# Expert rows added into one row per token by an accumulating indirect DMA, and the residual sum kept in the output

## The chip, the cores and the metric

The kernel runs on one core of one Trainium2 chip. The metric is device time in microseconds (us), the median of three runs. All arithmetic on TensorE is float32 split into a high and a low float32r part. Lower is better.

## The reference, cut to what matters

One layer of a hybrid backbone over 2048 tokens of width 1024 (and 256 context tokens). The token mixing (retention and a state-space part) ends in `y`; what this case touches comes behind it.

```python
x = x + g1 * rmsnorm(y, norm_post_mix)            # residual of the mixing
h = rmsnorm(x, norm_pre_ffn) * (1.0 + sc2) + sh2
out = hier_moe(h, ...)                            # 32 experts, each token goes to two
x = x + g2 * rmsnorm(out, norm_post_ffn)

# hier_moe: group by argmax of 4 logits, then top 2 of its 8 experts
w_top = softmax(top_v) * gate_g[:, None]          # two weights per token
# slots sorted by expert, each expert padded to blocks of 128 rows
hid = silu(xb @ w_gate[e]) * (xb @ w_up[e])       # 128 x 512
yb  = hid @ w_down[e]                             # 128 x 1024
out = zeros.at[slot_tok].add(yb * slot_w[:, None])
```

Each of the 2048 tokens has two expert rows, 4096 rows in all. They fill 48 blocks of 128 slots here (6144 slots), so a third of the slots are padding.

## The kernel before, in words

Stages run one after another, each as a block in which every engine (SP, GpSimd as POOL, TensorE as PE, ScalarE as ACT, VectorE as DVE) has its own stream and waits on semaphores: `modulation`, `projection`, `convolution`, `states`, `mixing`, `residual`, `experts`, `combine`. The change touches the last three.

`residual` (L1512) goes over 16 tiles of 128 tokens. PE makes the output projection, ACT and POOL the norm's root, DVE forms `x1 = x + g1*norm(y)`, which ACT's queue stores to the DRAM tensor `x1` (L1763); then the second norm `h2` is stored too (L1785). DVE's `choose` and `place` find the two experts and the slot of each token; `wtop` keeps its two weights in SBUF (L1840, L1841). POOL first fills the DRAM table `ids` (one entry per slot: token, destination row) with padding entries (token 0, destination `SKIP`, L1655 to L1661), and then scatters 128 entries for each of the two choices of a tile into it (L1680). SP loads the tiles two ahead and, at the fourth, prefetches the weights of expert 0 (6 MB, L1901 and L1904).

`experts` (L1907) goes over 32 experts in a loop of registers, and over the blocks of each: one to several. An expert's last block also prepares the next one's weights (`high` on ACT, L2127, and `low` on DVE, L2171, in three thirds, each behind a load by SP, which waits until the third's buffer is free). For block b:

- POOL (`load`, L2028): `advance` waits until the scatter before it has landed, and moves the destination rows on by two small copies (L2014, L2017). It waits until PE has transposed the x of block b-1, loads `ids` of block b (L2033), waits for it, issues the gather of 128 rows of `h2` into `e_x` (L2002), waits for y of block b-2 and issues its scatter into `ys` (L2026). Only one scatter, one `ids` buffer and one `e_x` buffer exist.
- PE: gate and up products in two halves (L2081, L2082, L2085), then the transpose of half of the hidden rows (L2069), of the next block's x (`turn_x`, L2062) and of the other half, then the down product (L2100).
- ACT and DVE: SiLU (L2132), the product `hid` (L2177), high and low parts of `hT` (L2139, L2182) and of the next x (L2120, L2164), and half of y each (L2147, L2189).

`ys` has 2 x 2048 rows: choice k of token t is written to row k*2048 + t. Slots of padding gather token 0, and their scatter row lies out of bounds, so the DMA skips it.

`combine` (L2200) goes over the 16 tiles with three buffers. SP loads two rows of `ys` per token and one of `x1`; DVE forms w0*y0 + w1*y1 (L2262, L2264); ACT squares and sums (L2251); POOL takes the root (L306, L308); DVE multiplies by it and adds `x1` (L2269, L2272); ACT's queue stores the result (L2245). A tile's first DVE step waits for the store of three tiles before.

Of the kernel before, what the change touches and what calls it, by code (L numbers as in the profile page):

```python
# [27 lines left out]
P = 128  # L28
# [21 lines left out]
SKIP = 1 << 20  # L50
EPS = 1e-6
# [98 lines left out]
def routing_globals_of(kit):  # L150
# [10 lines left out]
        "wtop": kit.sb("wtop", [P, 2, NL]),  # L161
# [1350 lines left out]
def residual(nc, kit, io, g, dram):  # L1512
# [3 lines left out]
    with ExitStack() as st:  # L1516
# [21 lines left out]
        token = kit.sb("o_token", [P, NL, 2, 2], I32, stack=st)  # L1538
        none = kit.sb("o_none", [P, NE * STRIDE // P, 2], I32, stack=st)
# [24 lines left out]
        o_in = kit.landing("o_const_in", dmas=2)  # L1564
        ruled = kit.counter("o_const_ready", 8)
        ids_init = kit.landing("o_ids_init")
        ids_out = kit.landing("o_ids_out", dmas=2)
        zeroed = kit.counter("o_zeroed", 5)
# [51 lines left out]
        def _(sp):  # L1620
# [33 lines left out]
        def _(pool):  # L1654
            nc.gpsimd.memset(none[:, :, 0], 0).then_inc(zeroed.sem, 1)  # L1655
            nc.gpsimd.memset(none[:, :, 1], SKIP).then_inc(zeroed.sem, 1)
# [4 lines left out]
            pool.dma_start(dram["ids"].rearrange("(p n) o -> p (n o)", p=P), none[:].rearrange("p n o -> p (n o)")).then_inc(ids_init.sem(0), 16)  # L1661
# [3 lines left out]
            for k in range(2):  # L1665
                nc.gpsimd.tensor_scalar(token[:, :, k, 0], row[:], 0, None, ALU.add).then_inc(ruled.sem, 1)
                nc.gpsimd.tensor_scalar(token[:, :, k, 1], row[:], k * SEQ, None, ALU.add).then_inc(ruled.sem, 1)
# [17 lines left out]
            pool.wait_ge(ids_out.sem(0), ids_out.at(NL - 1))  # L1685

# [63 lines left out]
        def _(act):  # L1750
            def body(t, use, s):
# [7 lines left out]
                if there(t - 1):  # L1759
# [3 lines left out]
                    act.dma_start(tile_of(dram["x1"], t - 1), x1[:, 1 - s]).then_inc(x1_out.sem(1 - s), 16)  # L1763
# [28 lines left out]
        def _(dve):  # L1792
# [40 lines left out]
            def place(r):  # L1833
# [6 lines left out]
                link(V.reciprocal(g["wtop"][:, 0, r:r + 1], dn[:]))  # L1840
                link(V.tensor_tensor(g["wtop"][:, 1, r:r + 1], g["wtop"][:, 0, r:r + 1], ex[:, s], ALU.mult))  # L1841
# [65 lines left out]
def experts(nc, kit, io, g, dram):  # L1907
# [7 lines left out]
    with ExitStack() as st:  # L1915
# [3 lines left out]
        ids = kit.sb("e_ids", [P, 2], I32, stack=st)  # L1919
# [17 lines left out]
        none = kit.counter("e_rows_none", 3)  # L1937
# [438 lines left out]
```

## Time and profile before

| | us |
|---|---|
| median of three runs | 2709.36 (2709.01 to 2710.21) |
| the profiled execution | 2709.29 |
| its span, first to last instruction | 2707.6 |

| Stage, us from the span's start | what it is |
|---|---|
| 1366 to 1671 | residual |
| 1671 to 2607 | experts, 48 blocks |
| 2607 to 2707.6 | combine, 16 tiles |

Over the span PE is busy 85%, DVE 52%, ACT 41%, POOL 24%. The profile counts 408.16 MB read from HBM and 110.43 MB written. A busy time is the sum of an engine's instructions; issuing a plain DMA is not counted in it. An "idle before" in brackets names what released the instruction. A granted clock of 1.0 is full speed of TensorE (2.4 GHz), 0.5 is half.

### The profile page before, as it was taken

The numbers are of one execution on the slowest core, as the hardware profiler recorded it, in microseconds if no ns is written. First come the engines' busy times: TensorE is split into PE (matmuls) and PEld (weight loads), VectorE is DVE, ScalarE is ACT, GpSimd is POOL, SyncE is SP. The second block draws the span as 40 slices with busy tenths as digits, with TensorE's granted clock in tenths as the row PEclk, the third lists the DMA queues.
The fourth block names the chain that finished last, engine by engine and source line by source line (L and its number), as shares of the span: only waits on it lengthen the run. The fifth ranks groups of instructions, "written<-read, shape, count | busy, mean of one in ns | idle before, by whom it ended". The sixth has DMA issues, their size and how long they took to land. (4 is left out here: it accounts for less than half of the span.)

```text
span 2707.6 us, 36235 instructions
## 1 busy us (share of the span) xinstructions
PE 2294.0 (85%) x11848; PEld 1888.1 (70%) x11849; DVE 1419.3 (52%) x1825; ACT 1097.3 (41%) x1597; POOL 652.7 (24%) x727
## 2 busy tenths in 40 slices
PE   5899997999994726799968993999999999999930
PEld 2688887999994316688856882777777777777730
DVE  2333332111112876687855775384766655538857
ACT  2433333222320321455532322475666555547821
POOL 0000000000001336588721323222122112112322
PEclk9899998999996869899988995999999999999975
DMA  7222224112125759655444332397788867649968
GB/s 257 87 93 93 93 93 133 47 67 74 48 80 181 292 180 354 225 185 182 145 147 175 133 125 96 113 367 257 242 291 289 286 205 264 226 158 325 367 236 319
DMA packets 297390, 509.48 MB, mean 188 GB/s; under 512 B 35760, under 2 KB 210256, under 8 KB 295120
## 3 DMA queue, kind: packets, MB, share of 16 engines
q1 hardware_dynamic: 263904, 403.20, 43.1%
q0 software_dynamic: 21904, 63.54, 6.6%
q10 hardware_dynamic: 11520, 41.95, 3.8%
q8 instruction: 35, 0.57, 0.1%
q14 instruction: 27, 0.22, 0.0%
HBM read 408.16 MB, written 110.43 MB: 192 GB/s over the span
## 5 line engine op out<-in xcount | busy, mean ns | idle before, releaser
L2171 DVE TENSOR_TENSOR e_w_low<-e_w_whole,e_w_high 128x2048 fp32r<-128x2048 f32 x192 | 432.0, 2292 | 82.7 <-ACT e_w_high L2127 82.3
L2127 ACT ACTIVATE e_w_high<-e_w_whole 128x2048 fp32r<-128x2048 f32 x192 | 356.4, 1909 | 17.6 <-PEq L1516 12.3
L2081 PE MATMUL e_pG<-e_w_high,e_xT 128*128 128x512 f32 x768 | 305.0, 397 | 1.2 <-ACT e_xT L2120 1.2
L2082 PE MATMUL e_pG<-e_w_low,e_xT 128*128 128x512 f32 x768 | 305.1, 397 | 0.0
L610 PE MATMUL proj_acc<-w_high,hT_high 128*128 128x512 f32 x672 | 266.1, 396 | 6.9 <-DVE hT_low L645 5.7
L610 PE MATMUL proj_acc<-w_low,hT_high 128*128 128x512 f32 x672 | 263.2, 392 | 0.0
L610 PE MATMUL proj_acc<-w_high,hT_low 128*128 128x512 f32 x672 | 263.1, 391 | 0.0
L2100 PE MATMUL e_pY<-e_w_high,e_hT 128*128 128x512 f32 x768 | 221.6, 400 | 0.0
L2085 PE MATMUL e_pG<-e_w_high,e_xT 128*128 128x512 f32 x768 | 194.9, 395 | 0.0
L306 POOL TENSOR_TENSOR stat<-stat,eps 128x1 f32<-128x1 f32 x36 | 10.8, 299 | 728.2 <-ACT xn L514 728.2
L2081 PEld LDWEIGHTS e_pG<-e_w_high,e_xT 128*128 128x128 f32 x768 | 145.2, 189 | 36.8 <-issue 1.6
L2082 PEld LDWEIGHTS e_pG<-e_w_low,e_xT 128*128 128x128 f32 x768 | 145.1, 189 | 35.5
L2085 PEld LDWEIGHTS e_pG<-e_w_high,e_xT 128*128 128x128 f32 x768 | 144.1, 188 | 35.1
L600 PE MATMUL proj_acc<-hT_high,w_high 128*128 128x256 f32 x576 | 165.2, 287 | 0.0
L2100 PEld LDWEIGHTS e_pY<-e_w_high,e_hT 128*128 128x128 f32 x768 | 140.4, 188 | 34.3
L600 PE MATMUL proj_acc<-hT_low,w_high 128*128 128x256 f32 x576 | 163.8, 284 | 0.0
L600 PE MATMUL proj_acc<-hT_high,w_low 128*128 128x256 f32 x576 | 163.6, 284 | 0.0
L524 ACT ACTIVATE hT_whole<-xT,cols 128x128 f32<-128x128 f32 x288 | 104.6, 469 | 144.1 <-PE xT L579 142.7
L610 PEld LDWEIGHTS proj_acc<-w_high,hT_high 128*128 128x128 f32 x672 | 127.3, 189 | 36.3 <-DVE hT_low L645 6.1
L1715 PE MATMUL r_py<-r_w_high,r_yT 128*128 128x512 f32 x512 | 147.1, 404 | 0.6 <-DVE r_w_low L1865 0.5
L610 PEld LDWEIGHTS proj_acc<-w_high,hT_low 128*128 128x128 f32 x672 | 127.1, 189 | 26.9
L610 PEld LDWEIGHTS proj_acc<-w_low,hT_high 128*128 128x128 f32 x672 | 127.4, 190 | 25.3
(290 smaller groups left out, 4414.1 us busy)
## 6 DMA issues: line engine op xcount, KB each, us to landing
e_w_whole<-in_moe_w_gate_dram SPq DMA_DIRECT2D x64, 1024.0 KB, 7.7
e_w_whole<-in_moe_w_up_dram SPq DMA_DIRECT2D x64, 1024.0 KB, 10.8
e_w_whole<-in_moe_w_down_dram SPq DMA_DIRECT2D x64, 1024.0 KB, 9.4
xt<-in_x_dram SPq DMA_DIRECT2D x32, 512.0 KB, 5.4
wm_rest<-in_w_mod_dram POOLq DMA_DIRECT2D x8, 2048.0 KB, 12.2
c_yy<-rows_done SPq DMA_DIRECT2D x32, 512.0 KB, 7.4
by_token<-tok SPq DMA_DIRECT2D x16, 768.0 KB, 5.6
m_tok<-by_token SPq DMA_DIRECT2D x16, 768.0 KB, 4.2
```

The costliest lines, as they stand in the source:

```text
L306: nc.gpsimd.tensor_tensor(out, ssq, g["eps"][:, EPS_OF[count]:EPS_OF[count] + w], ALU.add).then_inc(eps_added.sem, 1)
L524: m = nc.scalar.activation(hraw[:, k], xT[:, k], ACT.Identity, bias=g["cols"][:, 0, k, c:c + 1], scale=g["cols"][:, 1, k, c:c + 1])
L600: m = nc.tensor.matmul(bank[:, b * 2 * P:(b + 1) * 2 * P], a[:, PLACE[c], k, w], h[:, s, k], start=(k == 0 and n == 0), stop=(k == KD - 1 ...
L610: m = nc.tensor.matmul(bank, h[:, s, k, span], (wh if high_ else wl)[:, PLACE[c], k], start=(k == 0 and n == 0), stop=(k == KD - 1 and n = ...
L1715: m = nc.tensor.matmul(py[:, s, n], yT[:, s, part, k], with_[:, k, n * 512:(n + 1) * 512], start=(k == 0 and part == 0 and with_ is wh), s ...
L2081: nc.tensor.matmul(pG[:, half], xT[:, 0, k], wh[:, half, w], start=(k == 0), stop=False)
L2082: nc.tensor.matmul(pG[:, half], xT[:, 0, k], wl[:, half, w], start=False, stop=False)
L2085: m = nc.tensor.matmul(pG[:, half], xT[:, 1, k], wh[:, half, k * 512:(k + 1) * 512], start=False, stop=(k == KD - 1))
L2100: m = nc.tensor.matmul(pY[:, n], hT[:, part, k], with_[:, 2, c0:c0 + 512], start=(k == 0 and part == 0 and with_ is wh), stop=(k == DE // ...
L2127: nc.scalar.activation(wh[:, third, part], raw[:, third, part], ACT.Copy).then_inc(whs.sem, 1)
L2171: nc.vector.tensor_tensor(wl[:, third, part], raw[:, third, part], wh[:, third, part].bitcast(F32), ALU.subtract).then_inc(wls.sem, 1)
```

## The change

1. `ys` shrinks to one row per token and 128 spare rows (2176 rows). `residual` fills it with zeros from SBUF by one DMA of POOL; the table of slots is filled with (SKIP, spare row, weight 0) in four DMAs.
2. A slot's entry has three words: token, destination row, weight. The weight goes through the table instead of `wtop`.
3. `experts`: the gather skips padding rows by a bounds check. DVE copies the weight out of `ids` (`weigh`), POOL waits for that before it loads the next `ids`; `hid` becomes silu * weight * up in one instruction. The scatter adds to its rows (`compute_op=ALU.add`) in all 128 slots; padding adds to the spare rows.
4. The start of `experts` on POOL also loads the token numbers and makes spare rows of them, clears `e_x`, and sends a scatter of zeros to the spare rows.
5. `residual` stores x + mixing in the output itself. `combine` loads one tile of `ys`, squares it on ACT, takes the root, makes one DVE multiply, and POOL adds the result to the output by DMA (`accum_op=ALU.add`). It has four buffers.

```diff
@@ residual
-        none = kit.sb("o_none", [P, NE * STRIDE // P, 2], I32, stack=st)
+        none = kit.sb("o_none", [P, NE * STRIDE // P // 4, IDS], I32, stack=st)
+            sp.dma_start(spare[:], io["rel"][:, 2, :]).then_inc(spare_in.sem(0), 16)
...
-            nc.gpsimd.memset(none[:, :, 0], 0).then_inc(zeroed.sem, 1)
-            nc.gpsimd.memset(none[:, :, 1], SKIP).then_inc(zeroed.sem, 1)
+            nc.gpsimd.memset(none[:, :, 0], SKIP).then_inc(zeroed.sem, 1)
+            nc.gpsimd.memset(none[:, :, 2], 0).then_inc(zeroed.sem, 1)
+            nc.gpsimd.memset(zero[:], 0.0).then_inc(zeroed.sem, 1)
...
-            pool.dma_start(dram["ids"].rearrange("(p n) o -> p (n o)", p=P), none[:].rearrange("p n o -> p (n o)")).then_inc(ids_init.sem(0), 16)
+            pool.wait_ge(spare_in.sem(0), spare_in.at(0))
+            nc.gpsimd.tensor_scalar(none[:, :, 1], spare[:], float(SEQ - 1), None, ALU.add).then_inc(spared.sem, 1)
+            pool.wait_ge(spared.sem, spared.at(0))
+            for part in dram["ids"].rearrange("(q p n) o -> q p (n o)", q=4, p=P):
+                pool.dma_start(part, none[:].rearrange("p n o -> p (n o)")).then_inc(ids_init.sem(0), 16)
+            halves = dram["ys"].rearrange("(p a) (h d) -> p (a h) d", p=P, h=2)
+            pool.dma_start(halves, zero[:].unsqueeze(1).to_broadcast([P, halves.shape[1], D // 2])).then_inc(ys_init.sem(0), 16)
             pool.wait_ge(o_in.sem(0), o_in.at(0))
...
-                    act.dma_start(tile_of(dram["x1"], t - 1), x1[:, 1 - s]).then_inc(x1_out.sem(1 - s), 16)
+                    act.dma_start(io["out0"][0, (t - 1) * P:t * P, :], x1[:, 1 - s]).then_inc(x1_out.sem(1 - s), 16)
...
-                link(V.reciprocal(g["wtop"][:, 0, r:r + 1], dn[:]))
-                link(V.tensor_tensor(g["wtop"][:, 1, r:r + 1], g["wtop"][:, 0, r:r + 1], ex[:, s], ALU.mult))
+                w0, w1 = (token[:, r, k, 2:3].bitcast(F32) for k in range(2))
+                link(V.reciprocal(w0, dn[:]))
+                link(V.tensor_tensor(w1, w0, ex[:, s], ALU.mult))
@@ experts
-                pool.indirect_dma_start(xb[:], None, dram["h2"], bass.IndirectOffsetOnAxis(ap=ids[:, 0:1], axis=0)).then_inc(x_in.sem(0), 16)
-
-            nc.gpsimd.memset(ids[:], SKIP).then_inc(none.sem, 1)
-            nc.gpsimd.memset(held[:], SKIP).then_inc(none.sem, 1)
+                pool.indirect_dma_start(xb[:], None, dram["h2"], bass.IndirectOffsetOnAxis(ap=ids[:, 0:1], axis=0), bounds_check=SEQ - 1, oob_is_err=False).then_inc(x_in.sem(0), 16)
+
+            nc.gpsimd.memset(xb[:], 0.0).then_inc(none.sem, 1)
             nc.gpsimd.memset(y[:], 0.0).then_inc(none.sem, 1)
+            pool.dma_start(held[:, 0:1], io["tokens"][:, 0:1], allow_slow_non_contiguous=True).then_inc(none_in.sem(0), 16)
+            pool.wait_ge(none_in.sem(0), none_in.at(0))
+            for at in (ids[:, 1:2], held[:, 1:2]):
+                nc.gpsimd.tensor_scalar(at, held[:, 0:1], SEQ, None, ALU.add).then_inc(none.sem, 1)
             pool.wait_ge(none.sem, none.at(0))
-            pool.indirect_dma_start(dram["ys"], bass.IndirectOffsetOnAxis(ap=held[:, 1:2], axis=0), y[:], None, bounds_check=2 * SEQ - 1, oob_is_err=False).then_inc(y_out.sem(0), 16)
+            nc.gpsimd.tensor_copy(held[:, 0:1], held[:, 1:2]).then_inc(spared.sem, 1)
+            pool.wait_ge(spared.sem, spared.at(0))
+            pool.wait_ge(none.sem, none.at(0))
+            pool.indirect_dma_start(dram["ys"], bass.IndirectOffsetOnAxis(ap=held[:, 1:2], axis=0), y[:], None, compute_op=ALU.add).then_inc(y_out.sem(0), 16)
...
                 pool.wait_ge(xTt.sem, xTt.at(b - 1))
+                pool.sem_inc(junk.sem, 1)
+                pool.wait_ge(weighed.sem, weighed.at(b - 1))
                 pool.sem_inc(junk.sem, 1)
                 pool.dma_start(ids[:], dram["ids"][bass.ds(row, P), :]).then_inc(ids_in.sem(0), 16)
...
-                    nc.vector.tensor_tensor(hid[:, half * 256:(half + 1) * 256], sg[:, half], pG[:, half, 1], ALU.mult).then_inc(hids.sem, 1)
+                    if half == 0:
+                        dve.wait_ge(weighed.sem, weighed.at(b))
+                    nc.vector.scalar_tensor_tensor(out=hid[:, half * 256:(half + 1) * 256], in0=sg[:, half], scalar=weight[:, 0:1], in1=pG[:, half, 1], op0=ALU.mult, op1=ALU.mult).then_inc(hids.sem, 1)
...
                     if half == 0:
                         xT_low(b + 1)
+                weigh(b + 1)
                 if following is not None:
                     low(following, 1)
...
+            def weigh(b):
+                dve.wait_ge(hids.sem, hids.at(b - 1))
+                dve.wait_ge(x_in.sem(0), x_in.at(b))
+                nc.vector.tensor_copy(weight[:], ids[:, 2:3].bitcast(F32)).then_inc(weighed.sem, 1)
@@ combine
-    B = 3
+    B = 4
...
+            def add(t):
+                pool.wait_ge(outs.sem, outs.at(t))
+                pool.dma_start(io["out0"][0, t * P:(t + 1) * P, :], v[:, t % B], accum_op=ALU.add).then_inc(o_out.sem(t % B), 16)
...
+                if t:
+                    add(t - 1)
...
+                sp.dma_start(yy[:, t % B], dram["ys"][t * P:(t + 1) * P, :]).then_inc(y_in.sem(t % B), 16)
...
+                nc.scalar.activation(sq[:], yy[:, t % B], ACT.Square, accum_out=ss[:, t % B, 0:1]).then_inc(ssq.sem, 1)
...
+                nc.vector.scalar_tensor_tensor(out=v[:, s], in0=yy[:, s], scalar=ss[:, s, 1:2], in1=g["mod"][:, 3], op0=ALU.mult, op1=ALU.mult).then_inc(outs.sem, 1)
@@ program
-        "x1": scratch("after_mixing", (NL, P, D)),
-        "ids": nc.dram_tensor("tokens_sorted", (NE * STRIDE, 2), I32).ap(),
-        "ys": scratch("rows_done", (2 * SEQ, D)),
+        "ids": nc.dram_tensor("tokens_sorted", (NE * STRIDE, IDS), I32).ap(),
+        "ys": scratch("rows_summed", (SEQ + P, D)),
```

## Rows read from the trace of the kernel before

**Rows 1.** Windows view, experts: stretch, busy us, clock, DMA share, GB/s

```profile
1690.00:2602.00 912.00, 888.62 (x4040) 713.39 (x4040) 580.15 (x477) 544.37 (x524) 198.16 (x242) 0.99 0.74 257
```

**Rows 2.** Waits view, experts stage: who waited for whom, us in total, times, longest

```profile
POOL e_rows_held L2014 <- DMA rows_done<-e_y,e_rows_held: 254.0, 49, 7.1
```

**Rows 3.** Line L2033, the load of ids: POOL's idle time before it; its landing

```profile
  PE e_pX L2062: 138.8, 30
  POOL e_rows_held L2017: 15.3, 18
DMA to landing us min/median/max: 1.9/5.2/6.0
```

**Rows 4.** Timeline of POOL, one block of a dense stretch: start, us, line, idle before

```profile
1777.45 1.02 POOL L2026 DMA_INDIRECT rows_done<-e_y,e_rows_held  x1 [0.60 <-issue]
1785.52 1.77 POOL L2014 COPY e_rows_held<-e_rows_held 128x1 int32<-128x1 int32 x1 [7.05 <-DMA rows_done<-e_y,e_rows_held]
1788.50 0.58 POOL L2033 DMA_DIRECT2D e_ids<-tokens_sorted  x1 [0.85 <-POOL e_rows_held L2017]
1794.73 1.00 POOL L2002 DMA_INDIRECT e_x<-second_norm,e_ids  x1 [5.65 <-ACT e_y L2147]
1796.33 1.02 POOL L2026 DMA_INDIRECT rows_done<-e_y,e_rows_held  x1 [0.60 <-issue]
```

**Rows 5.** Timeline of POOL: first and last of twelve ids loads with short idle time

```profile
1696.98 0.58 POOL L2033 DMA_DIRECT2D e_ids<-tokens_sorted  x1 [1.67 <-PE e_pX L2062]
...
2423.22 0.58 POOL L2033 DMA_DIRECT2D e_ids<-tokens_sorted  x1 [1.98 <-PE e_pX L2062]
```

**Rows 6.** Timelines of PE and DVE in that block: `turn_x` and low half of hT

```profile
1786.16 1.04 PE L2062 MATMUL e_pX<-ident,e_x 128*128 128x128 f32 x8
...
1805.03 1.04 PE L2062 MATMUL e_pX<-ident,e_x 128*128 128x128 f32 x8
...
1789.43 0.41 DVE L2182 TENSOR_TENSOR e_hT<-e_pH,e_hT 128x256 fp32r<-128x256 f32 x1
```

**Rows 7.** Tiles e_x, then e_y: issue to landing of the gathers, then the scatters

```profile
DMA to landing us min/median/max: 4.1/7.2/8.7
...
DMA to landing us min/median/max: 2.1/6.9/9.0
```

**Rows 8.** Windows, the last of the dense stretches

```profile
2520.00:2560.00 40.00, 38.03 (x175) 30.50 (x174) 34.03 (x25) 31.81 (x27) 12.73 (x10) 1.00 1.06 368
```

**Rows 9.** Timeline, start of experts

```profile
1673.37 1.00 POOL L2008 DMA_INDIRECT rows_done<-e_y,e_rows_held  x1 [0.82 <-POOL e_y L2006]
...
1675.66 2.32 POOL L2014 COPY e_rows_held<-e_rows_held 128x1 int32<-128x1 int32 x1 [1.29 <-DMA rows_done<-e_y,e_rows_held]
...
1687.20 1.02 POOL L2002 DMA_INDIRECT e_x<-second_norm,e_ids  x1 [5.47 <-DMA e_ids<-tokens_sorted]
...
1694.24 1.97 PE L2062 MATMUL e_pX<-ident,e_x 128*128 128x128 f32 x8 [31.74 <-DMA e_x<-second_norm,e_ids]
```

**Rows 10.** Windows, combine in full swing

```profile
2625.00:2680.00 55.00, 0.00 (x0) 0.00 (x0) 42.59 (x40) 10.78 (x20) 17.87 (x20) 0.50 1.00 378
```

**Rows 11.** Groups by line and form, combine: busy us, mean ns, idle us and releaser

```profile
L2269 DVE SCALAR_TENSOR_TENSOR c_v<-c_v,c_ss,mod 128x1024 f32<-128x1024 f32 x16 | 20.5, 1279 | 0.7 <-POOL c_ss L308 0.7
L2272 DVE TENSOR_TENSOR c_v<-c_v,c_x 128x1024 f32<-128x1024 f32 x16 | 19.6, 1225 | 0.6
```

**Rows 12.** Timeline, start and end of combine

```profile
2607.84 0.82 SPq L2231 DMA_DIRECT2D c_yy<-rows_done  x2
...
2703.27 1.22 DVE L2272 TENSOR_TENSOR c_v<-c_v,c_x 128x1024 f32<-128x1024 f32 x1
```

**Rows 13.** Windows, first part of residual

```profile
1380.00:1395.00 15.00, 14.86 (x63) 11.59 (x62) 12.13 (x14) 7.54 (x9) 5.18 (x8) 0.91 0.17 38
1395.00:1409.00 14.00, 12.66 (x64) 10.33 (x63) 8.08 (x7) 4.09 (x6) 1.47 (x4) 1.00 0.42 151
```

**Rows 14.** Timeline of POOL in residual: the first root of the norm

```profile
1393.61 0.19 POOL L306 TENSOR_TENSOR r_ss<-r_ss,eps 128x1 f32<-128x1 f32 x1 [8.95 <-ACT r_sq L1779]
```

More of the change, by code:

```diff
@@ L50 @@
 SKIP = 1 << 20
+IDS = 3
 EPS = 1e-6
@@ L1564, in residual @@
         o_in = kit.landing("o_const_in", dmas=2)
+        spare_in = kit.landing("o_spare_in")
         ruled = kit.counter("o_const_ready", 8)
-        ids_init = kit.landing("o_ids_init")
+        ids_init = kit.landing("o_ids_init", dmas=4)
         ids_out = kit.landing("o_ids_out", dmas=2)
-        zeroed = kit.counter("o_zeroed", 5)
+        zeroed = kit.counter("o_zeroed", 6)
+        zero = kit.sb("o_zero", [P, D // 2], stack=st)
+        ys_init = kit.landing("rows_summed_init")
+        spared = kit.counter("o_spare_rows_set")
         step = kit.counter("o_step")
@@ L1666, in _ @@
                 nc.gpsimd.tensor_scalar(token[:, :, k, 0], row[:], 0, None, ALU.add).then_inc(ruled.sem, 1)
-                nc.gpsimd.tensor_scalar(token[:, :, k, 1], row[:], k * SEQ, None, ALU.add).then_inc(ruled.sem, 1)
+                nc.gpsimd.tensor_scalar(token[:, :, k, 1], row[:], 0, None, ALU.add).then_inc(ruled.sem, 1)
             def body(t, use, s):
@@ L1918, in experts @@
         wl = kit.sb("e_w_low", [P, 3, THIRD], F32R, stack=st)
-        ids = kit.sb("e_ids", [P, 2], I32, stack=st)
+        ids = kit.sb("e_ids", [P, IDS], I32, stack=st)
+        weight = kit.sb("e_row_weight", [P, 1], stack=st)
         held = kit.sb("e_rows_held", [P, 2], I32, stack=st)
@@ L1936, in experts @@
         taken = kit.counter("e_rows_taken")
-        none = kit.counter("e_rows_none", 3)
+        none = kit.counter("e_rows_none", 4)
+        spared = kit.counter("e_rows_spared")
+        none_in = kit.landing("e_spare_rows_in")
+        weighed = kit.counter("e_row_weight_on", 1, credit=1)
         whs = kit.counter("e_w_high_ready", 6)
@@ L2158, in _ @@
         def _(dve):
-            for x_ in (xTl, hids, hTl, yd, wls):
+            for x_ in (xTl, hids, hTl, yd, wls, weighed):
                 dve.sem_inc(x_.sem, x_.credit)
@@ L2195, in _ @@
             xT_low(0)
+            weigh(0)
             low(0, 2)
@@ L2252, in _ @@
                 if t:
-                    store(t - 1)
+                    act.wait_ge(ssq.sem, ssq.at(t - 1))
+                if t >= B:
+                    act.wait_ge(rstd.sem, rstd.at(t - B))
+                nc.scalar.activation(sq[:], yy[:, t % B], ACT.Square, accum_out=ss[:, t % B, 0:1]).then_inc(ssq.sem, 1)
         @block.vector
         def _(dve):
-            def add(t):
+            for t in range(NL):
                 s = t % B
-                dve.wait_ge(y_in.sem(s), y_in.at(t // B))
+                dve.wait_ge(rstd.sem, rstd.at(t))
@@ L2273, in _ @@
-            for t in range(NL + 1):
-                if t < NL:
-                    add(t)
-                if t >= 1:
-                    finish(t - 1)
+                nc.vector.scalar_tensor_tensor(out=v[:, s], in0=yy[:, s], scalar=ss[:, s, 1:2], in1=g["mod"][:, 3], op0=ALU.mult, op1=ALU.mult).then_inc(outs.sem, 1)
 def program(nc, io):
```

49 lines of the change are left out of this document (12 added, 37 removed).

## The prediction

> **What bounds the kernel now.** I read the windows by stage first. In the experts stage, 912 us long, PE is busy 888.6 us at a clock of 0.99 [rows 1]. So experts is bound by PE. Combine has no work for PE, and is bound by something else: in full swing its DMA share is 1.00 at 378 GB/s [rows 10], while DVE is busy 42.6 of 55 us. Combine is bound by bytes.
>
> The second view is the waits in experts, because the change puts a slower transfer into POOL's loop. POOL waits 254 us for its scatters, 49 times [rows 2]. That costs nothing as long as POOL is early. How early it is stands before the load of ids: POOL goes on either when PE has read the x before (it then has time to spare) or at once after its own copies (it has none). In 30 of 48 blocks it waits for PE, 138.8 us in all; in 18 it doesn't wait [rows 3]. Of the 30, twelve have 1.7 to 2.9 us to spare, mean 2.2 [rows 5] (the first and the last of them); the 18 others have 3 to 7.3 us.
>
> The third view is one block of those without slack [rows 4]. Scatter issued 1777.45, landed 1785.5, ids load 1788.50, gather 1794.73, next scatter 1796.33: a loop of 18.88 us in which POOL waits for nothing but DMAs. PE's own period there is from `turn_x` at 1786.16 to the next, at 1805.03, by the same loop of about 18.9 us. So in these 18 blocks two loops run side by side with the same period, and whatever lengthens the scatter lengthens POOL's loop by as much. In such stretches the DMA share goes up to 1.06 at 368 GB/s, and in the last of them PE is already down to 38.0 of 40 us [rows 8].
>
> **The change, part by part.**
>
> *The adding scatter.* Before, it wrote the real rows only, and landed in 6.9 us (2.1 with no rows, 9.0 at most) [rows 7]. Now each of 128 rows is read from DRAM, added and written. No row of before shows such a transfer. Call X the time by which it lands later. Below, X = 0: the write alone is the same or (with the padding rows) more, so I exclude a gain. Above, X = 7.2, the median of a gather [rows 7], if reading the rows and writing them follow each other with nothing in common. I take X = 3.5, half of that: each engine's share of eight rows can be read while others are written, but the engines move twice the bytes on their reading side in a stretch where they are full.
> In the 18 blocks with no slack all of X is late: 18 x 3.5 = 63 us. In the twelve with 2.2 us it is 12 x 1.3 = 16 us. The other 18 hide it. Sum 79 us. A longer period thins out the traffic: one expert's 6 MB then go over 22.4 instead of 18.9 us, and the three transfers of the loop (ids 5.2 median against 1.9 at best, gather 7.2 against 4.1, scatter 6.9 against 2.1 with no rows) [rows 3, 7] get part of their queueing back. I take off a third: **+53 us**. What is late next is the gather: PE's `turn_x` waits for x.
>
> *The wait for `weigh`.* DVE copies the weight behind its second hT low part, which starts at 1789.43 and ends at 1789.84 [rows 6]; the ids load, now at 1788.50, then comes at about 1790.9, 2.4 us later. Queued behind it on POOL are ids, gather and scatter; PE waits for the gather. The gather issued at 1794.73 [rows 4] would go at 1797.1 and land 7.2 us later, at 1804.3, where `turn_x` is at 1805.03 [rows 6]. With the longest landing, 8.7, it would be late by 0.8. Where the scatter is late by more than 2.4 this wait is covered by it. I count 0; between 0 and 0.8 x 18 = 14 us if the scatter is not late.
>
> *The `hid` product.* One three-operand instruction with a weight per row takes 1279 ns on 1024 elements where the plain product takes 1225 [rows 11], 0.05 us more. PE waits for the second half of `hid` in each block: 48 x 0.05 = **+3 us**. The tiny copy of `weigh` is hidden by PE's down product. The skipped padding in the gathers saves DMA time, which I leave in the third taken off above.
>
> *Start of experts.* PE waits here only for x [rows 9]. Two memsets instead of one add 0.9 us, the load of token numbers with its wait 2 to 6 (an ids load, which is as small, takes 1.9 to 6.0 [rows 3]), three tiny instructions 1, and the scatter of zeros now moves 128 rows: it landed 2.3 us after its issue at 1673.37 [rows 9] and will need 6.9. In return the two copies behind it, 2.3 and 2.0 us under DVE's load, come when DVE is done and take 0.2 each: minus 3.9. I take **+7 us** (3 to 12).
>
> *Zero fill of `ys`.* 2176 rows x 4 KB = 8.9 MB in one DMA, behind the four of the table. From 1380 to 1395 the share is 0.17, then 0.42 until 1409 [rows 13]: 12.5 + 8.1 = 20.6 us of free engines, at 378 GB/s 7.8 MB. The last 1.1 MB meets the prefetch of expert 0's weights, which starts at 1409 and holds up the next loads of y, so it is paid: **+3 us**. If none of it were hidden, 8.9/0.378 = 24 us. POOL must be through before its first root at 1393.6, for which it now idles 8.95 us [rows 14]; the six added instructions should fit.
>
> *End of experts.* The last scatter is waited for by all: **+2 us**, less than X, as nothing else is in flight.
>
> *Combine.* Before: per tile two rows, `x1` and the store, 4 x 0.524 = 2.1 MB, 33.6 MB in all. Now one row, the reading of the output and its writing: 25.2 MB. The difference of 8.4 MB at 378 GB/s [rows 10] is 22.2 us. DVE has one instruction instead of four, and four buffers cover the landing. The tail gets longer: DVE's last instruction starts at 2703.27 and the store landed at the end of the span, 2707.6 [rows 12]; now POOL issues it and the add reads first, 3 us more. **-19 us**. If the adder counts its SBUF side as one more transfer the gain is 0; if the adding store is latency bound there may be a loss of a few us (four in flight at 14 us each are 3.5 us per tile, under the present 5.7).
>
> *Sum.* 53 + 0 + 3 + 7 + 3 + 2 - 19 = +49 us on the profiled execution's 2709.3, which stands 0.07 us from the median of the three runs: **2758 us**.
>
> **A rule of the skill, weighed.** The row is the scatter's landing of 6.9 us and the gather's of 7.2 in loaded stretches, 4.1 at best [rows 7]. The Trainium skill (DMA: Bandwidth & Descriptors, Anatomy of one DMA) puts a transfer from GpSimd at about 2.0 us plus its bytes at 436 GB/s, and its section "SDMA does more than copy" places the adder inline with the data stream. By that a scatter of 128 rows takes 3.2 us and an adding one, as an estimate with the bytes counted twice, 4.4: X would be 1.2 and the rest of the sum would give about 2722. The trace agrees with the size of a quiet landing (4.1 for a gather) but not with a loaded one.
>
> **Rivals.**
> 1. *The add is nearly free* (X between 0.5 and 2): the engines' adder works in the stream. The size of a quiet transfer speaks for it; the share of 1.06 in the dense stretches speaks against it, as there the second read has to queue. With X = 1.2: 18 x 1.2 = 22, plus 3 + 5 + 3 + 1 - 22 = +12: 2721 us.
> 2. *Faster: combine's gain stands alone.* It decides if X stays under about 0.5, because POOL's loop then keeps to PE's 18.9 us and the fewer bytes of the gathers pay the rest. Combine gives -22, hid 3, start 4, zero fill 2: -13, or 2696 us. For it: combine is plainly bound by bytes. Against it: the 18 blocks without slack, of which each microsecond of X costs 18 us; a gain needs X under 0.7.
> 3. *Read and write in sequence* (X about 7): 18 x 7.2 = 130, 12 x 5 = 60, and a few of the light ones; less a third is 127, with a start of 12, end 4 and a combine of -10: +139 with the rest, 2848 us. For it: only one scatter is ever in flight, so that its latency and not its rate counts.
>
> **Chances.** The forecast (X from 2 to 5, 2735 to 2800) 0.45; rival 1 0.22; rival 2 0.15; rival 3 0.13; 0.05 for something else, the zero fill or a blocked POOL in residual. The range has to reach into rivals 1 and 3 and leaves out most of rival 2: 2700 to 2850. What can be told from no change is about 0.2%, 5.4 us. Faster than 2704: rival 2, 0.15. Within 5.4 us: the lower edge of rival 1, 0.07. Slower: 0.78.
>
> **What would show it.** The profile after should show scatters landing around 10 us instead of 6.9; a period of `turn_x` of 21 to 22.5 us in the single-block experts (1750 to 1860 and 2440 to 2560) with PE waiting for x there, and unchanged 18.4 to 18.9 in most two-block experts; the ids load 2.4 us later after `turn_x` where the scatter is in time; the first `turn_x` 7 us later behind the end of residual; and combine at about 4.3 us per tile instead of 5.7. The prediction is wrong if the scatters land in under 8 us, if POOL still waits for PE in 30 blocks, or if combine does not get shorter.

## The result, and the profile after

The changed kernel takes **2754.89 us** (median of 4 runs, 2746.06 to 2758.09) against 2709.78 us of the kernel before in the same session (2709.01 to 2712.65). The ratio is 1.0159, with a 95% interval of 1.0135 to 1.0184: slower by 1.6%. The profiled execution has a span of 2756.5 us, 48.9 more than before.

Where it went, from the starts of four instructions in both traces (the first `e_w_high` of ACT, the first `turn_x`, the last `e_y` of ACT, combine's first load) and the end:

| stretch | before, us | after, us | difference | forecast |
|---|---|---|---|---|
| up to the start of experts | 1671.5 | 1677.3 | +5.8 | +3 |
| start of experts to first `turn_x` | 22.7 | 30.0 | +7.3 | +7 |
| the blocks of experts | 905.5 | 969.5 | +64.0 | +56 (53 + 0 + 3) |
| end of experts | 8.1 | 12.0 | +3.9 | +2 |
| combine | 99.8 | 67.7 | -32.1 | -19 |

Of the +5.8, 4.7 were there when residual began (its first memset at 1372.13 instead of 1367.40), in stages that the change doesn't touch; residual itself gave about 1.

First the windows of the changed kernel, then one of the kernel before, with the columns of [rows 1, 8, 10]: stretch, length, busy time (and instructions) of PE, weight load, DVE, ACT and POOL, clock, DMA share, GB/s.

```profile
1707.00:2677.00 970.00, 910.15 (x4040) 731.10 (x4040) 588.01 (x526) 542.87 (x524) 295.03 (x241) 0.97 0.78 240
1795.00:1825.00 30.00, 23.85 (x99) 19.30 (x98) 19.40 (x16) 17.72 (x15) 9.01 (x7) 0.89 0.94 299
2700.00:2745.00 45.00, 0.00 (x0) 0.00 (x0) 15.58 (x13) 13.38 (x24) 19.40 (x38) 0.50 1.05 267
```

```profile
1694.00:2600.00 906.00, 888.62 (x4040) 713.39 (x4040) 579.73 (x477) 544.06 (x524) 197.44 (x241) 0.99 0.74 257
```

PE runs the same 4040 matmuls in both and is idle 970 - 910.15 = 59.9 us, where it was 906 - 888.62 = 17.4: 42.5 us more. It is also busy 21.5 us more with them: the granted clock of the stretch fell from 0.99 to 0.97, and in the 30 us around one late x it is 0.89. Together they are the +64.0. So a late x costs twice, as a wait and in the matmuls behind it.

The waits of the changed kernel in the stretch from 1700 to 2655 us (who waited for whom, us in total, times, longest), against [rows 2]; then the idle time before its ids load, against [rows 3]:

```profile
POOL e_rows_held L2040 <- DMA rows_summed<-e_y,e_rows_held: 334.3, 47, 9.6
```

```profile
  DVE e_row_weight L2229: 76.2, 29
  POOL e_rows_held L2043: 16.5, 17
DMA to landing us min/median/max: 1.9/5.0/5.7
```

Landings in the changed kernel, of the tiles `e_x` (gathers), then `e_y` (scatters), against [rows 7], and then what PE waited for x:

```profile
DMA to landing us min/median/max: 3.2/6.9/9.6
...
DMA to landing us min/median/max: 6.0/9.7/12.0
```

```profile
PE e_pX L2090 <- DMA e_x<-second_norm,e_ids: 85.0, 13, 38.8
```

The scatter lands in 9.7 us where it took 6.9; the gather lands about as before (6.9 us against 7.2). Of the 85.0 us that PE waits for x, 38.8 are the first block (31.7 before); the other 46.2 us stand in 12 blocks, where there were none. POOL no longer waits for PE ahead of its ids load. It waits in 29 blocks for DVE's copy of the weight.

One dense stretch shows how the two meet. POOL in the changed kernel, by time (start, us busy, idle before and releaser), against [rows 4]:

```profile
1771.82 2.95 POOL L2022 DMA_INDIRECT e_x<-second_norm,e_ids  x1 [5.36 <-DMA e_ids<-tokens_sorted]
1775.08 2.47 POOL L2052 DMA_INDIRECT rows_summed<-e_y,e_rows_held  x1 [0.30 <-issue]
1786.49 0.37 POOL L2040 COPY e_rows_held<-e_rows_held 128x1 int32<-128x1 int32 x1 [8.95 <-DMA rows_summed<-e_y,e_rows_held]
1787.03 2.04 POOL L2043 COPY e_rows_held<-e_ids 128x1 int32<-128x1 int32 x1 [0.17 <-POOL e_rows_held L2040]
1790.04 0.61 POOL L2061 DMA_DIRECT2D e_ids<-tokens_sorted  x1 [0.98 <-POOL e_rows_held L2043]
1796.17 2.91 POOL L2022 DMA_INDIRECT e_x<-second_norm,e_ids  x1 [5.52 <-DMA e_ids<-tokens_sorted]
1799.39 2.47 POOL L2052 DMA_INDIRECT rows_summed<-e_y,e_rows_held  x1 [0.30 <-issue]
1809.30 0.18 POOL L2040 COPY e_rows_held<-e_rows_held 128x1 int32<-128x1 int32 x1 [7.43 <-DMA rows_summed<-e_y,e_rows_held]
1809.64 0.18 POOL L2043 COPY e_rows_held<-e_ids 128x1 int32<-128x1 int32 x1 [0.17 <-POOL e_rows_held L2040]
1811.08 0.60 POOL L2061 DMA_DIRECT2D e_ids<-tokens_sorted  x1 [1.26 <-DVE e_row_weight L2229]
1815.71 1.04 POOL L2022 DMA_INDIRECT e_x<-second_norm,e_ids  x1 [4.03 <-DMA e_ids<-tokens_sorted]
```

and beside it DVE, then the `turn_x` of PE, in the same stretch:

```profile
1773.77 2.29 DVE L2199 TENSOR_TENSOR e_w_low<-e_w_whole,e_w_high 128x2048 fp32r<-128x2048 f32 x1
...
1783.92 0.14 DVE L2229 COPY e_row_weight<-e_ids 128x1 f32<-128x1 f32 x1
1784.53 4.49 DVE L2199 TENSOR_TENSOR e_w_low<-e_w_whole,e_w_high 128x2048 fp32r<-128x2048 f32 x2 [0.46 <-ACT e_w_high L2155]
...
1795.88 4.49 DVE L2199 TENSOR_TENSOR e_w_low<-e_w_whole,e_w_high 128x2048 fp32r<-128x2048 f32 x2 [0.45 <-ACT e_w_high L2155]
...
1810.15 0.14 DVE L2229 COPY e_row_weight<-e_ids 128x1 f32<-128x1 f32 x1
```

```profile
1780.31 1.04 PE L2090 MATMUL e_pX<-ident,e_x 128*128 128x128 f32 x8
1805.61 1.97 PE L2090 MATMUL e_pX<-ident,e_x 128*128 128x128 f32 x8 [6.15 <-DMA e_x<-second_norm,e_ids]
1826.27 1.03 PE L2090 MATMUL e_pX<-ident,e_x 128*128 128x128 f32 x8
```

The scatter issued at 1775.08 lets POOL go on after 11.4 us, in [rows 4] after 8.1, and the next gather goes 24.4 us after the last. Its issue, at 1796.17, lies inside DVE's conversion of weights from 1795.88 to 1800.37 and takes 2.91 us; the gather at 1815.71, where no conversion runs, takes 1.04. It is so throughout: 21 of the 49 gathers start while a conversion is running and take 2.3 to 3.1 us to issue. The other 28, one of which starts in a conversion's last 0.1 us, take 1.04 to 1.09, also where a conversion starts during the issue. PE waits 6.15 us for x, and its eight transposes then take 1.97 us at the lower clock (1.2 of the two levels 1.2 and 2.4 GHz) instead of 1.04. The period of `turn_x` is 25.3, 20.7, 19.7 and 23.2 us here, a mean of 22.2 instead of 18.9.

### The profile page after: what moved, and what is told of

It is laid out like the page before. It is cut to its first block and busy times, and to the rows that moved or that the text cites. A ratio compares the mean times of both kernels' runs of the same rounds, so it can differ in the third digit from the quotient of the medians.

```text
span 2756.5 us, 36312 instructions
## 1 busy us (share of the span) xinstructions
PE 2324.9 (84%) x11848; PEld 1909.9 (69%) x11849; DVE 1378.3 (50%) x1826; ACT 1096.4 (40%) x1597; POOL 762.2 (28%) x752
## 2 busy tenths in 40 slices
DMA packets 295260, 503.17 MB, mean 183 GB/s; under 512 B 35066, under 2 KB 209690, under 8 KB 292992
## 5 line engine op out<-in xcount | busy, mean ns | idle before, releaser
L2199 DVE TENSOR_TENSOR e_w_low<-e_w_whole,e_w_high 128x2048 fp32r<-128x2048 f32 x192 | 431.3, 2289 | 76.2 <-ACT e_w_high L2155 76.2
L2155 ACT ACTIVATE e_w_high<-e_w_whole 128x2048 fp32r<-128x2048 f32 x192 | 356.3, 1908 | 13.4 <-PEq L1516 12.1
L2128 PE MATMUL e_pY<-e_w_high,e_hT 128*128 128x512 f32 x768 | 230.2, 412 | 0.0
L2128 PEld LDWEIGHTS e_pY<-e_w_high,e_hT 128*128 128x128 f32 x768 | 146.3, 196 | 34.7
L2022 POOL DMA_INDIRECT e_x<-second_norm,e_ids x49 | 89.2, 1821 | 202.8 <-DMA e_ids<-tokens_sorted 187.7
## 6 DMA issues: line engine op xcount, KB each, us to landing
wm_rest<-in_w_mod_dram POOLq DMA_DIRECT2D x8, 2048.0 KB, 12.4
```

The costliest lines, as they stand in the source:

```text
L2128: m = nc.tensor.matmul(pY[:, n], hT[:, part, k], with_[:, 2, c0:c0 + 512], start=(k == 0 and part == 0 and with_ is wh), stop=(k == DE // ...
L2155: nc.scalar.activation(wh[:, third, part], raw[:, third, part], ACT.Copy).then_inc(whs.sem, 1)
L2199: nc.vector.tensor_tensor(wl[:, third, part], raw[:, third, part], wh[:, third, part].bitcast(F32), ALU.subtract).then_inc(wls.sem, 1)
```

## The experiments

All ratios are to the kernel before, run on the same chip in the same job. "Experts" is the stretch from the first `turn_x` to the last `e_y` in the profiled execution, 905.5 us before and 969.5 after. Two kernels below leave this stretch as it is and tell how well it repeats from job to job: e8 with 969.2, e9 with 905.6. But within a job the whole time of one kernel spreads by some us (e1: 2710.78 to 2724.01), and a stretch is read from one execution.

**Which half of the change costs: the add or the weight.** In e1 the two scatters write (`compute_op=ALU.add` is gone); what is stored is then not the sum. In e2 the weight, its copy and both waits for it are gone; the rows are then not weighed. In e5 both are gone.

```diff
-  ...held[:, 1:2], axis=0), y[:], None, compute_op=ALU.add)          # e1, e5
+  ...held[:, 1:2], axis=0), y[:], None)
-  dve.wait_ge(weighed.sem, weighed.at(b))                            # e2, e5
-  nc.vector.scalar_tensor_tensor(out=hid[...], in0=sg[:, half], scalar=weight[:, 0:1], in1=pG[...], ...)
+  nc.vector.tensor_tensor(hid[...], sg[:, half], pG[:, half, 1], ALU.mult)
-  weigh(b + 1)          # DVE, and POOL's wait for it ahead of the ids load
```

> The kernel after, but the scatters of experts write their 128 rows instead of adding to them (a token's row then holds its last expert's contribution only). Theory A, the landing of the adding scatter sits in POOL's loop (it lands in 9.7 us where the plain one of before took 6.9): the plain write of 128 rows lands in 7 to 8 us, the single-block experts go back to a period near 19 to 20 us, and the total falls by 35 to 55 us, to about 2700 to 2720. Theory B, POOL waits for DVE's copy of the weight (29 waits, 76 us in the trace of after): that wait is unchanged, total within 8 us of after's 2755. Theory C, it is the number of rows (all 128 instead of the real ones) and POOL's longer issue, not the add: less than 15 us gained.

> The kernel after without the weights: the hidden rows are the plain product of SiLU and up, DVE copies nothing out of ids, and POOL's load of ids waits for PE alone as before (the weighting of the expert rows is left out). Theory A (landing): the ids load comes 2 us earlier where the scatter had landed by then, but the blocks that are late are late by the scatter: total down 3 to 15 us, 2740 to 2752. Theory B (wait for the weight): down by 35 us or more, to 2720 or less. The hid product alone is worth 3 us by 48 x 0.05.

> The kernel after with both of the first two edits at once: scatters write instead of adding, and the weights are left out (plain hid product, no copy, no wait of POOL for it). In the traces so far the experts part, from the first turn_x to the last y, took 905.5 us before, 969.5 after, 932.3 without the add and 932.6 without the weight. Theory D, two lengthenings of one loop of POOL, which is free up to a slack and is paid beyond it: with both gone the loop is back inside its slack and the part takes 906 to 915 us, total 2685 to 2695. Theory E, two independent costs of 37 us each: they would add up to 895 us or less, faster than before. Theory F, the common rest (128 rows per scatter, bounds-checked gather, POOL's issue): the part stays above 922 us.

| | time, us | ratio (95%) | experts, us | gather issue, mean | scatter landing, median |
|---|---|---|---|---|---|
| e1, no add | 2715.16 | 1.002 (1.0005 to 1.0035) | 932.3 | 2.08 | 8.7 |
| e2, no weight | 2709.27 | 0.9994 (0.9979 to 1.0009) | 932.6 | 1.44 | 9.6 |
| e5, neither | 2693.69 | 0.9934 (0.9917 to 0.9951) | 909.8 | 1.47 | 7.6 |

What follows, from the experts' stretch: what is left in e5 (padding rows written to spare rows, the bounds check of the gather) costs 909.8 - 905.5 = 4.3 us. On top of it the weight alone costs 932.3 - 909.8 = 22.5 us and the add alone 932.6 - 909.8 = 22.8, but both together 969.5 - 909.8 = 59.7, 14.4 more than their sum. The profiled executions lie up to 4.2 us from the medians of their kernels, so each of these sizes is good to some us; by the ratios of the whole kernels (each times 2710 us) they are 23 for the weight, 16 for the add and 61 for both. Either way two costs that each stay small are together far more than their sum. That is how one loop with slack behaves when two delays are put into it. The waits for x of these two kernels, first block included (e1, then e2), come to 22.2 and 12.1 us behind the first block, where both delays give 46.2; the last line is what is left of POOL's slack in e2:

```profile
PE e_pX L2090 <- DMA e_x<-second_norm,e_ids: 59.5, 13, 37.3
```

```profile
PE e_pX L2088 <- DMA e_x<-second_norm,e_ids: 50.8, 6, 38.7
```

```profile
POOL e_ids L2059 <- PE e_pX L2088: 4.2, 2, 3.3
```

In e2, which has no wait for DVE, POOL's 138.8 us of slack of [rows 3] are down to 4.2: the later scatter has eaten it in nearly every block.

**Is it the place of the weight's copy?** DVE copies the weight behind the low part of the next xT and the second low half of hT. In e3 it does so ahead of both:

```diff
                     if half == 0:
+                        weigh(b + 1)
                         xT_low(b + 1)
-                weigh(b + 1)
```

> The kernel after with one line moved: DVE copies the next block's weight before it forms the low half of the next x, and so some 2 us earlier, ahead of two instructions. Theory A: down 2 to 8 us. Theory B: down 25 us or more, as each of the waits of POOL for this copy gets 2 us shorter and the gather is earlier by as much.

Measured: 2723.87 us, 1.0039 (1.0023 to 1.0056); experts 937.4. Moving one instruction of 0.14 us gives back 32.1 of the 64.0 us. The mean issue of a gather falls from 1.82 to 1.35 us, as 10 gathers instead of 21 start inside a conversion of weights. Against e2, which has no weight at all, 4.8 us are left (937.4 - 932.6). So beside the add most of the weight's cost was the moment of its copy, and little of it the copy or the product.

**Is it the wait for the scatter?** In e4 the rows of a scatter are copied to a third column, and POOL waits for the last scatter only ahead of the next one, behind the ids load and the gather. e6 is e4 with the early copy of e3.

```diff
 def advance(b):
-    pool.wait_ge(y_out.sem(0), b * 16 + 16)
...
 def scatter(b):
+    pool.wait_ge(y_out.sem(0), b * 16 + 16)
+    nc.gpsimd.tensor_copy(held[:, 2:3], held[:, 1:2]).then_inc(moved.sem, 1)
+    pool.wait_ge(moved.sem, moved.at(b))
```

> The kernel after with POOL's wait for the scatter before moved: a third column holds the destination rows that are in flight, so that ids of block b and the gather go out first and only the next scatter waits for the one before. The add, the weights and all rows stay. Theory A: the scatter is out of the gather's loop, all periods fall to 18.4 to 19 us, total down 45 to 60 us, to 2695 to 2710. Theory B: the ids load still waits for the weight, total down by less than 15 us. Theory C (traffic of the added reads slows all transfers, gathers and weights too): PE still waits for x or weights in the dense stretches, total 2725 to 2740.

> The kernel after with the wait for the scatter before moved behind the gather (e4) and DVE's copy of the weight moved ahead of the low half of x (e3); everything is computed. Theory D: e4 left 923.7 us for the experts part, with 12 periods above 19.2 us; the earlier weight takes the gather's issue out of DVE's conversion and brings it to 910 to 918, total 2690 to 2701. Theory G, what is left in e4 is traffic (weights and added reads at a DMA share over 1 in the single-block experts): no change against e4's 2706 within 4 us.

Measured: e4 2705.85 us, 0.9972 (0.9962 to 0.9982), experts 923.7; e6 2706.49 us, 0.9977 (0.9965 to 0.9989), experts 923.0. Both compute everything and are faster than before. The waits of e4 in the stretch from 1700 to 2625 us:

```profile
PE e_pX L2095 <- DMA e_x<-second_norm,e_ids: 38.8, 7, 36.1
ACT e_w_high L2160 <- DMA e_w_whole<-in_moe_w_up_dram: 16.2, 14, 1.9
ACT e_y L2180 <- DMA rows_summed<-e_y,e_rows_held: 10.3, 6, 1.9
ACT e_w_high L2160 <- DMA e_w_whole<-in_moe_w_down_dram: 8.3, 8, 1.9
```

The scatter lands as late as in the changed kernel (9.7 us), but PE waits only 2.7 us for x behind the first block. So the 46 us of waits and the clock behind them needed the scatter in POOL's loop. With it out of the loop, the place of the weight's copy is worth nothing (e6). What is left, 18 us against the experts of before, goes with weights that come late (24.5 us of ACT's waits, 5.3 before) and with `e_y` waiting for its buffer; PE itself waits 25.4 us for `hid`, 15.5 before. Which of these it comes from was not taken apart; e6 excludes the moment of the weight's copy, e12 below the padding rows.

Whether e4 repaired the change or improved on the kernel before is told by e11, the same move in the kernel before:

> The kernel before with nothing but the move of e4: a third column holds the rows of a scatter, and POOL waits for the last scatter only ahead of the next. Theory P (the POOL loop of before had slack; its waits for the scatter end under the dense blocks): no difference, 2708 to 2714. Rival (the loop was already at its edge in the two-block experts): up to 5 us faster, 2703 to 2708, and then a part of what e4 gained over the changed kernel is not a repair of the change but was to be had in the kernel before.

Measured: 2714.48 us against 2713.49, ratio 1.0001 (0.9989 to 1.0013), experts 904.4. The scatter's wait cost the kernel before nothing that shows, so what e4 gave is a repair.

**Do the padding rows matter?** The change adds the padding rows to spare rows. In e7 they have a number out of bounds and are dropped, the load of the spare rows' table goes, and the add stays. e12 is the same with the move of e4.

```diff
-  nc.gpsimd.memset(none[:, :, 0], SKIP)
+  nc.gpsimd.memset(none[:, :, 0:2], SKIP)
-  pool.wait_ge(spare_in.sem(0), spare_in.at(0))
-  nc.gpsimd.tensor_scalar(none[:, :, 1], spare[:], float(SEQ - 1), None, ALU.add)
-  ...y[:], None, compute_op=ALU.add)
+  ...y[:], None, bounds_check=SEQ - 1, oob_is_err=False, compute_op=ALU.add)
```

> The kernel after, but padding slots are skipped by the adding scatter, as before the change: destination out of bounds and a bounds check, no spare rows. A third of the 6144 rows is not read, added and written. If rows count (theory F): light blocks land in 4 to 5 us instead of 6.4, the single-block experts with their nearly full blocks gain little; experts part down 8 to 20 us, start of experts down 4 us, total 2730 to 2745. If only the add and the wait for the weight count: total within 6 us of after.

> The decoupled scatter of e4 with padding rows that are left out by the bounds check rather than added to a spare row, as in e7. Where the traffic of the dense blocks is what is left (theory G), the packets saved for padding rows help: e7 took 17 us out of the experts of the changed kernel, and half of it, 5 to 10 us, should be left here: experts 914 to 919, the whole 2692 to 2702. If those 17 us came from the shorter landing of the scatter, which e4 has hidden already, nothing: experts 922 to 925, the whole 2703 to 2712 (e7 lost up to 15 us in the residual, which can come again here).

Measured: e7 2751.58 us, 1.0153 (1.0126 to 1.0181), experts 952.3; e12 2720.49 us, 1.0029 (1.0017 to 1.004), experts 921.0. The experts of e7 gain 17.2 us, those of e12 only 2.7: the packets saved shorten the landing (8.8 us at the median in e7), which e4 has hidden. But residual, from its first memset to the start of experts, takes 321.6 us in e7 (1367.5 to 1689.1) and 322.4 in e12 (1369.9 to 1692.3), where it takes 305.2 in the changed kernel (1372.1 to 1677.3): some 17 us are lost there. SyncE's queue in residual shows where, first the changed kernel, then e12 (start, us, line, count):

```profile
1376.23 5.52 SPq L1644 DMA_DIRECT2D r_wr<-in_moe_w_re_dram  x4
...
1383.02 0.43 SPq L1631 DMA_DIRECT2D r_y<-mixed  x1
```

```profile
1373.83 29.77 SPq L1643 DMA_DIRECT2D r_wr<-in_moe_w_re_dram  x4
...
1405.66 0.43 SPq L1631 DMA_DIRECT2D r_y<-mixed  x1
```

and POOL's issue of the zero fill in both, the changed kernel first:

```profile
1380.71 1.24 POOL L1670 TENSOR_SCALAR o_none<-o_one_up 128x128 int32<-128x128 f32 x1 [7.58 <-DMA o_one_up<-in_rel_dram]
1382.25 2.46 POOL L1673 DMA_DIRECT2D tokens_sorted<-o_none  x4 [0.30 <-POOL o_none L1670]
1384.69 1.78 POOL L1675 DMA_DIRECT2D rows_summed<-o_zero  x1
```

```profile
1373.61 1.78 POOL L1671 DMA_DIRECT2D rows_summed<-o_zero  x1
```

In the changed kernel POOL waits 7.58 us for a table before it issues the fill, and by then SyncE has issued its small loads. Without that wait the fill of 8.9 MB, and the four DMAs of the table with 0.8 MB, are ahead of them: the four loads of `r_wr` take 29.77 us to issue instead of 5.52 (29.30 in e7), and the next `r_y` comes 22.6 us later. A wait that looked like a cost was, by this order, the cover of the fill. It is shown by the two kernels without the wait only: a fill that is issued late on purpose was not run.

**What made the combine faster.** In e8 the combine's store writes instead of adding (x is then missing from the output). In e9 the experts are those of before with two rows per token, and the store adds; the load of `x1` and its addition on VectorE are gone, POOL issues the store, and there are four buffers instead of three. In e10, with the experts of e4, one row is read, `x1` is loaded from its own buffer, added on VectorE and stored plainly:

```diff
-  ...v[:, t % B], accum_op=ALU.add)          # e8, e10
+  ...v[:, t % B])
+  sp.dma_start(x1[:, t % B], dram["x1"][t])            # e10
+  nc.vector.tensor_tensor(v[:, s], v[:, s], x1[:, s], ALU.add)
```

> The kernel after, but combine's last DMA writes its tile instead of adding it to the output (x and mixing are left out of the result). The bytes shown by the profile stay the same. Theory H, an adding transfer occupies the DMA engines about twice as long as a plain one (combine runs at 3.83 us per tile with a share of 1.05 and only 270 GB/s counted): 2.6 to 3.0 us per tile, combine 67.7 to about 52 us, total 2735 to 2742. Theory I, the adding is free in the engines and combine is bound by something else: unchanged within 3 us.

> The kernel before with one half of the change alone: the residual stores its sum in the output and the combine stage adds to it by DMA; the experts still write two rows per token, and the combine reads both and weighs them. The other half (one row, with its weights and adding scatters) is left out. The experts should take their 905 us as before. Theory A (an adding packet holds an engine about as long as a read and a write): the combine moves as much as before, two rows read, one added, and gains only what the third load's wait cost: 90 to 97 us, the whole 2700 to 2710. Theory B (the add is done in passing, at the price of a plain store): three quarters of the traffic, 16 x 4.3 + 9 = 78 us, the whole 2688 to 2692. If the adding stores of 12.4 us make the stage wait for its buffers, over 100 us and no gain.

> The decoupled scatter of e4, with a combine that reads one summed row and x1 from its own buffer, adds them on VectorE and stores plainly. Against e4's combine of 66.9 us. Theory A (an adding store costs a read and a write of engine time): the same 67 to 72 us, the whole 2704 to 2711, so the gain of the combine came from the one row and not from the add by DMA. Theory B (the read of the destination is saved by the add): 16 x 4.25 + 9 = 77 us, the whole about 2715.

| | time, us | ratio (95%) | combine, us | per tile (512 KB each) |
|---|---|---|---|---|
| before | | | 99.8 | 2 rows, x1, store |
| after | | 1.0159 | 67.7 | 1 row, adding store |
| e8 | 2737.61 | 1.0082 (1.006 to 1.0104) | 47.4 | 1 row, store |
| e9 | 2700.20 | 0.9957 (0.9943 to 0.9971) | 88.6 | 2 rows, adding store |
| e10 | 2706.46 | 0.9979 (0.9968 to 0.999) | 68.1 | 1 row, x1, store |

The DMA queues in most of the combine, the changed kernel, then e8 (packets, MB, share of the engines' time):

```profile
q0 software_dynamic: 2264, 8.29, 64.1%
q1 hardware_dynamic: 2304, 8.39, 34.7%
...
out_dram<-c_v POOLq DMA_DIRECT2D x16, 512.0 KB, 12.4
```

```profile
q0 software_dynamic: 2376, 8.62, 36.3%
q1 hardware_dynamic: 2304, 8.39, 33.8%
...
out_dram<-c_v POOLq DMA_DIRECT2D x16, 512.0 KB, 7.4
```

In e8 a stored MB holds the engines as long as a loaded one. In the changed kernel an added MB holds them 64.1/8.29 against 34.7/8.39, 1.9 times as long; the counted bytes don't show it (267 GB/s at a share of 1.05). Three plain transfers per tile reach 404 GB/s, as the window of e10's combine shows (columns as above):

```profile
2645.00:2695.00 50.00, 0.00 (x0) 0.00 (x0) 33.73 (x28) 14.95 (x26) 21.50 (x42) 0.50 1.02 404
```

In e9's combine the queue with the adding stores holds the engines 46.8% for 8.51 MB, the loads 46.3% for 16.78 MB, 2.0 times as long per byte. So the add pays about the price of a read beside that of its write, 20.3 us over 16 tiles. The Trainium skill says of an accumulating transfer that it "reads its destination and writes it later" (DMA: Bandwidth & Descriptors, Rules for kernel authors); the queues here agree with the price of both. e10 agrees: with `x1` loaded by a plain DMA the combine takes 68.1 us, the same as with the add (67.7). The gain of the combine comes from the one row, and the add by DMA gives nothing there. One thing stands beside this: DVE waits for the adding stores of its buffers in 12 of the 16 tiles.

```profile
DVE c_v L2293 <- DMA out_dram<-c_v: 29.4, 12, 2.8
```

Four buffers at 3.83 us per tile are 15.3 us, which is also about one landing of 12.4 us and the way to it. As the share of 1.05 says that the engines are full as well, more buffers should give nothing; this was not run.

**A kernel that beats both.** e9, the kernel before with the combine's adding store, has the lowest ratio of those that leave nothing out: 2700.20 against 2713.49 us, 0.9957, where e4 has 0.9972 (the two intervals overlap). Its experts take 905.6 us as before, and its combine is 11.2 us shorter, 88.6 us where 90 to 97 were expected. The gain can't be saved bytes, as its add costs the engines a read and a write. Its windows count 314 GB/s for three of four transfers; with the unseen read that is, as an estimate, 419 GB/s, where [rows 10] had 378. Whether the fourth buffer, the missing instruction of VectorE or the other queue brought this was not taken apart: four buffers with a plain store were not run.

## Why the prediction came out, step by step

The direction and the size held: 2754.89 against 2758, in the forecast case. That the number is so close is luck. The +48.9 us of the profiled execution against +49 is made of misses that cancel: 8 us too few in the experts' blocks, 2 at their end and 3 ahead of them (where 4.7 us came from stages that the change doesn't touch), against 13 us too many left in the combine. And in the +56 for the blocks both large terms are wrong.

- **The wait for `weigh`: the step that failed.** It was counted as 0, "between 0 and 0.8 x 18 = 14 us if the scatter is not late", and held to be covered by a late scatter. It costs 22.5 us without the add (e1 less e5) and 36.9 beside it (969.5 - 932.6), the product included. Two things were missing. A wait that has cover in a block without slack is not covered when the loop has also lost its slack: the delays add up to one another. And the gather was moved by 2.4 us with its issue time kept at 1.0 us, where it now often starts inside DVE's conversion of weights and takes up to 3.1.
- **The adding scatter** was sized at 53 us and is 22.8 alone (e2 less e5), 37.2 beside the weight (969.5 - 932.3). The landing came as forecast (9.7 us at the median, "around 10"), but only a part of the later landing is the add: e5, with neither add nor weight, lands at 7.6, and e1, without the add, at 8.7. So X, forecast as 3.5, was 2.0 alone (9.6 in e2 less 7.6) and 1.0 beside the weight (9.7 less 8.7). With 2.0 the prediction's own recipe gives 18 x 2.0 less a third = 24 us, near the 22.8. A quiet add takes 6.4 us from issue to the next instruction of POOL, a plain write 4.4. Put in one order, 4.3 for the rest, 22.8 for the add and 36.9 for the weight make the 64.0 measured. Both terms were wrong, and 53 + 0 + 3 against 64 hides it.
- **The period of `turn_x`** in the single-block experts: 21 to 22.5 forecast, 22.2 in the mean. It was also to stay at 18.4 to 18.9 in the two-block experts; there single blocks now take 23.4, then 20.5 us. That is the failed step again.
- **Slack before the ids load.** The forecast took it as a sign of being wrong if POOL still waited for PE in 30 blocks. It waits for PE in none. It still waits in 29, but for DVE, and 76.2 us instead of 138.8.
- **PE's clock** was left out. Of the 64 us, 21.5 are PE's longer busy time for the same matmuls, at a granted clock of 0.97 instead of 0.99.
- **Start and end of experts**: +7 and +2 forecast, +7.3 and +3.9 measured. The scatter of zeros took 12.2 us from issue to the next instruction.
- **The zero fill**: +3 forecast, about +1 found, but for a reason that the prediction didn't see: its place behind the wait for the spare rows' table (e7, e12).
- **Combine**: -19 forecast, -32.1 measured. The 8.4 MB were right, and so was it that the add pays its read. Their rate was mis-sized: 25.2 MB at [rows 10]'s 378 GB/s would be 66.7 us, but in its steady part the changed combine runs at 3.83 us per tile (4.3 forecast), 3 x 0.524 MB at 411 GB/s. Why the kernel before reached only 378 is not shown: DVE waited for its stores there, but it does so after the change too. The tail is longer by more than the 3 us forecast: from DVE's last instruction to the end it is 10.8 us (2745.70 to 2756.5), where it was 4.3 [rows 12]. It is outweighed at the other end, where the first four tiles, whose buffers are free, follow each other every 2.0 us.
- **The rule of the Trainium skill** (DMA: Bandwidth & Descriptors, Anatomy of one DMA), with its fixed cost and rate, gave the estimate X = 1.2 and 2722 us. The add's own X of 1.0 to 2.0 is nearer to that than to 3.5. The 2722 us missed all the same, as this sum too had the wait for `weigh` at 0.

## What to carry to other kernels

Before a second delay goes into a loop of one engine, count the slack that the first one leaves, and look at what each instruction that is moved will lie beside; a weight with its copy of 0.14 us and the wait for it cost 22.5 us over 48 turns here, and 36.9 beside the add. If a transfer must get slower, take its landing out of the loop first: one column of row numbers and a wait moved behind the next gather turned +1.6% into -0.3%. An adding DMA saves instructions and buffers, not time of the DMA engines: count its bytes as a read and a write. And see which small loads a large fill is issued ahead of.

## What the runs showed of the hardware

- An adding DMA holds the DMA engines 1.9 times as long per byte as a plain one (64.1% for 8.29 MB against 34.7% for 8.39 MB), lands in 12.4 us where a plain store of 512 KB takes 7.4, and its read isn't in the counted bytes: the profile of e8 counts the same 503.17 MB as that of the changed kernel. In experts the queue of the scatters and gathers holds the engines 20.2% of 970 us with the add and 12.1% of 933 us without it (e1), for the same 42.1 MB. POOL needs 1.6 us to issue an adding indirect DMA and 1.0 for a plain one.
- An indirect gather's issue on POOL takes 2.3 to 3.1 us when it starts inside DVE's conversion of weights, a `tensor_tensor` with two SBUF inputs (21 of 49 in the changed kernel), and 1.04 to 1.09 otherwise. One that has begun is not stretched by a conversion that starts after it. The Trainium skill (SBUF — State Buffer, Who interferes with whom) says that such an instruction contends with a GpSimd instruction that reads SBUF, and only with its reads. The trace agrees in that the issue is stretched, and it waits for one DVE instruction and not for both: the first of the two, of 2.29 us, ends at 1798.17, the issue at 1799.08, 0.9 us later, while the second runs on until 1800.37. These 0.9 us are the same in nearly all of the stretched ones.
- With one large DMA of POOL (8.9 MB) issued ahead of them, the issue of four small loads on SyncE's queue took 29.8 us instead of 5.5 (e12; 29.3 in e7).
